# The first gather of expert rows also waits for a query weight

## The diff under test

In GpSimd's program, the gather of tile 0 waits for two things in place of one: the row numbers of batch 0, and the landing of `pq` 14, the last query weight but one. All later gathers come behind it in the same program. Nothing else differs.

```diff
             for g in range(LATE[0]):
                 if g == 0:
                     pool.wait_ge(rows_ready, 1)
+                    wait_landed(pool, "pq", KT - 2)
                 elif g == KEPT:
                     pool.wait_ge(rows_ready, 2)
                 wait_pair_free(pool, g)
```

## The program it belongs to

```python
q = (xb @ w_query).reshape(PEER_BLOCK, PEER_HEADS, 2, D_HALF)
s = jnp.einsum('thcd,ckd->thck', q, sub_keys).astype(jnp.float32)
top_s, top_i = lax.top_k(s, PEER_TOPK)
...
idx = i1 * N_KEYS + i2                       # 8 heads x 16 experts a token
g = jax.nn.softmax(best_s, axis=-1)
u = expert_u[idx]
a = jax.nn.gelu(jnp.einsum('thkd,td->thk', u, xb).astype(jnp.float32), approximate=False)
w = (g * a).astype(xb.dtype)
return jnp.einsum('thk,thkd->td', w, expert_v[idx])
```

## Baseline

| what | us |
|---|---|
| median of 3 runs | 432.52 (431.14 to 433.42) |
| span of the profiled execution, slowest core (7) | 427.5 |
| spans of the 8 cores | 422.2 to 427.5 |
| TensorE busy | 325.3 |
| VectorE busy | 207.4 |
| chain that ended last: waits for gathers (DMA) | 13% of the span |
| chain that ended last: VectorE | 13% |

### Profiler output for the unedited kernel

How to read it: one execution, slowest core, us unless ns; L and a number is a source line. 1 busy time by engine, 2 the same in 40 slices (tenths; PEclk the granted TensorE clock), 3 DMA queues, 4 the chain that set the end, 5 groups by cost and what they waited for, 6 DMA issues and landing times. The chain is left out here.

```text
span 427.5 us, 4960 instructions; the slowest of 8 cores (422.2 to 427.5 us)
## 1 busy us (share of the span) xinstructions
PE 325.3 (76%) x1975; PEld 146.4 (34%) x1975; DVE 207.4 (49%) x471; ACT 70.1 (16%) x181; POOL 56.6 (13%) x48
## 2 busy tenths in 40 slices
PE   3999999999978899967867719983866674575355
PEld 1444444444434554223323415541411221121123
DVE  5423000000461310130293399767799998568665
ACT  2532000000412200000030068300200110000002
POOL 2000000000000000000013002401223632312700
PEclk9999999999989755876675666886557766655668
DMA  8999999999999999999999999999978999999991
GB/s 237 323 341 343 334 345 343 334 344 339 343 335 338 338 337 343 324 343 343 343 337 352 345 345 345 342 343 343 322 273 279 320 337 333 350 344 346 349 346 75
DMA packets 16248, 139.95 MB, mean 327 GB/s; under 512 B 2087, under 2 KB 2471, under 8 KB 4281
## 3 DMA queue, kind: packets, MB, share of 16 engines
q1 hardware_dynamic: 10832, 75.77, 52.4%
q0 software_dynamic: 5056, 63.48, 43.0%
q10 hardware_dynamic: 336, 0.37, 0.4%
HBM read 142.99 MB, written 0.26 MB: 335 GB/s over the span
## 5 line engine op out<-in xcount | busy, mean ns | idle before, releaser
L416 POOL DMA_INDIRECT ring<-in_peer_uv,rows x30 | 43.8, 1461 | 334.6 <-DVE rows L1295 215.6
L827 PE MATMUL psum<-ring,hT 128*32 128x384 f32 x248 | 39.7, 727 | 30.3 <-DVE hT L1435 20.6
L1330 DVE SCALAR_TENSOR_TENSOR ring<-ring,keep,rows_sb 128x2048 f32<-128x2048 f32 x20 | 46.9, 2350 | 18.5 <-DMA ring<-in_peer_uv,rows 17.8
L1164 DVE COPY qp<-psum 128x512 f32<-128x512 f32 x1 | 0.7, 692 | 71.5 <-PE psum L513 71.5
L496 PE MATMUL psum<-ring,hT 128*128 128x512 f32 x64 | 34.9, 626 | 0.0
L1343 DVE SCALAR_TENSOR_TENSOR ring<-ring,psum 128x2048 f32<-128x2048 f32 x15 | 34.3, 2288 | 0.9 <-PE psum L809 0.4
L809 PE MATMUL psum<-rows_sb,ckv 32*128 32x512 f32 x96 | 21.7, 988 | 16.6 <-DVE ring L1343 16.0
L722 PE MATMUL psum<-ring,qpT 128*32 128x256 f32 x256 | 24.0, 528 | 12.8 <-DMA ring<-in_w_pq 12.2
L488 PE MATMUL psum<-ring,hT 128*64 128x512 f32 x128 | 31.5, 638 | 0.0
L1330 DVE SCALAR_TENSOR_TENSOR ring<-ring,rows_sb 128x2048 f32<-128x2048 f32 x12 | 27.3, 2286 | 2.7 <-PE psum L799 2.7
L996 ACT ACTIVATE acted<-dot 128x1 f32<-128x1 f32 (+1 forms) x32 | 6.6, 205 | 125.9 <-DVE ring L1343 73.8
(11 more groups left out here) (271 smaller groups left out, 434.8 us busy)
## 6 DMA issues: line engine op xcount, KB each, us to landing
ring<-in_w_ch SPq DMA_DIRECT2D x16, 1024.0 KB, 21.2
ring<-in_w_wo SPq DMA_DIRECT2D x16, 1024.0 KB, 24.6
ring<-in_w_pq SPq DMA_DIRECT2D x16, 1024.0 KB, 27.2
ring<-in_w_b SPq DMA_DIRECT2D x8, 1024.0 KB, 17.9
ring<-in_w_kvq SPq DMA_DIRECT2D x8, 960.0 KB, 19.3
ring<-in_w_uq SPq DMA_DIRECT2D x3, 768.0 KB, 14.4
ring<-in_x_all SPq DMA_DIRECT2D x2, 1024.0 KB, 8.9
ring<-in_w_uk SPq DMA_DIRECT2D x2, 1024.0 KB, 11.8
```

The lines of the kernel that those rows point to most:

```text
L416: pool.indirect_dma_start(o, None, source, bass.IndirectOffsetOnAxis(ap=index, axis=0), bounds_check=pieces * N_KEYS * N_KEYS - 1, oob_is_ ...
L827: mm(out_most[rows_of(j), :], mixing[:, g, :], v_part(g, j, 0, 3), start=False, stop=False)
L1330: ins = nc.vector.scalar_tensor_tensor(out=spare_slot if owner else slot("u", g), in0=slot("u", g), scalar=1.0 if g < KEPT else keep[:, g: ...
```

## Forecast, written ahead of the run

The prediction took DMA to bound the kernel from the first gather on. The hole at 312 to 322 us would shrink by about 3 us and the end with it: 432.5 - 3.0 = 429.5 us, range 427.5 to 431.8.

## Timing with the edit

Change in run time: +0.73%.

The changed kernel took 435.42 us (median of 9 runs) beside 431.71 us for the kernel before; the ratio of their times, taken here and below over undisturbed runs alone (so that it need not equal the quotient of the medians), is 1.0073, with a 95% interval of 1.0047 to 1.0099. It is slower by 0.7%, some 3.2 us. The forecast was 429.5 us.

A forecast was written before the change was run, and what follows sets the result against it.

The forecast's parts named there:

- the last query comes earlier: On TensorE: pq 15, alone on DMA, lands at about 230 to 231 us; the 2.68 us wait goes, about 3 us earlier.
- DMA stays busy while the gathers are held: From 222.04 to about 227 us: pq 15, 1 MB or 3 us at 345 GB/s, is still under way.
- its likeliest case: Whole kernel: tiles 12 and 15 go out near 294.5 and 315 us, and the time is 429.5 us.
- some 0.5 us: In the query weight loads: pq 14 may land this much earlier once the gathers are held.
- the gathers of tiles 0 to 5: Early gathers: land as before, with tile 5 at 266.8 us, and VectorE wanting it at about 268.
- the hole that was to be filled: DMA at 312 to 322 us, share 0.67, some 3.3 us lost; it shrinks by about 3 us.
- The other side: Early gathers: engines run dry about 2.5 us after pq 15, VectorE waits for tile 5; 434.5 us; slower by over 0.5%: 0.08.

## Review

### Why the prediction was wrong

**The main cause.** With the first gather held until the last query weight but one had landed, the DMA engines ran nearly dry on every core between the last weights and the first gathered bytes, and since DMA traffic sets the end of this kernel, the time went up by about as much: 3.7 us of DMA time lost between 222 and 242 us (mean share 0.82 of eight cores, 0.73 to 0.91, and 1.00 before), 3.2 us slower. Four kernels show it, the changed one and three others. With the first gather free and the second held in its place, DMA lost 0.1 us and the time was that of the kernel before (ratio 0.9998, interval 0.9956 to 1.0039), although the other early gathers still went out 6 us later than before; no core waited for a tile. With the first gather waiting for one weight earlier, 1.1 us and +1.5 us; for one weight later, 6.1 us and +5.8 us.

**Right: the last query comes earlier.** The prediction said that the last weight, no longer sharing DMA with the gathers, would be in time for TensorE behind four table steps. It was: the last query started 5.3 us after the one before it in the mean of eight cores, not 8.5 us, and the second pick of experts, counted from the row numbers of the first, came 2.9 us earlier, where about 3 had been forecast. The Trainium skill (DMA: Bandwidth & Descriptors, Queues, rings and completion order) says that an engine takes packets in turn from the queues that have work; that fits the delay before the change, when weights and gathers shared the engines and the last two weights were used 8.5 us apart; with no gather under way they landed 2.3 us apart.

**Wrong, and decisive: that DMA stays busy while the gathers are held, because the last query weight, 1 MB or 3 us, is still under way.** Two sizes in it were off. The first is what was left. When the last weight but one was seen, the last was nearly through: on the slowest core the windows from 228 us, about when the last weight but one was first used (228.49), show DMA shares of 0.47, 0.10 and 0.02, some 0.25 MB in all; by the DMA packets of the trace, 0.17 MB was left at that use, mean of eight cores (0.06 to 0.38), or 0.5 us at 345 GB/s, not 3. The second is the way to the first gathered bytes. GpSimd began its first gather 0.9 us after TensorE had begun to use that weight, and the first packet of the gather moved 2.5 us after that (mean of eight cores; on the slowest core from 229.43 to 232.4 us). So a gather issued on a landing brings bytes some 3.4 us after it, and what is still under way has to cover all of it. The prediction counted nothing for this way in its likeliest case. With the wait for one weight earlier about 1.0 MB, or 3 us, was left, and only 1.1 us of DMA time was lost. A smaller miss: the last weight but one came no earlier, where some 0.5 us had been allowed for; it was used 6.2 us behind the first row numbers, before the change 6.0.

The Trainium skill (DMA: Bandwidth & Descriptors, Anatomy of one DMA) gives about 2.0 us as the fixed cost of a DMA from GpSimd and puts most of it at the end, in confirming the last byte. By that breakdown the start is the small part. The traces differ for these gathers of 128 rows: with the change 1.9 to 3.3 us pass between the start of the instruction and its first packet, and the measurement decides.

**Wrong: that the gathers of tiles 0 to 5 (128 expert rows each, six of the seven early ones) should land as before, since the bytes ahead of them are the same.** The bytes are the same, the empty microseconds aren't. VectorE needs tile 5 ahead of the search. Seven of eight cores waited for it 1.9 to 4.2 us, where none had waited before, and counted from the first row numbers the mean core reached that tile 0.6 us later although its second pick had begun 2.9 us earlier. The earlier search had become a wait, and the row numbers for the later tiles came 1.0 us later, not 3 us earlier.

**Wrong: the hole that was to be filled.** The prediction took 3.3 us of idle DMA at 312 to 322 us from the slowest core (share 0.67). The other seven had 0.93 to 1.01 there. So the forecast gain rested on one core's lag in one execution. The gain did not come even where its condition was met: with the wait for one weight earlier the row numbers came 2.7 us earlier, the stretch from 312 to 322 us was full on all eight cores (0.98 to 1.01), and the kernel was 0.35% slower, by about what DMA lost early on.

**The other side was named but held too unlikely.** The prediction's way to a slower kernel, engines that run dry once the last weight is through, gave 434.5 us by this mechanism, with 2.5 us lost; it was 3.7 us. Slower by over 0.5% had a chance of 8%, and the range ended at 431.8 us.

**Open.** After the hole, from 242 to 300 us, the mean core moved 335 GB/s with the change and 343 before, at the same DMA share of 0.99; that is worth an estimated 1.4 us (58 us times 8 over 343). The stretch from 300 to 415 us ran at 341 instead of 334 GB/s. No run isolates either. Open too is what a later search costs: with the change kept and the last query held until tile 0 had landed, the row numbers came 2.2 us later than with the change and the time was 1.5 us longer, but the two intervals overlap.

### What to carry to other kernels

Where DMA traffic sets the end, a transfer held back to let another through pays only if what is still queued covers the whole way from the released wait to the new transfer's first bytes; here that was some 3.4 us, or 1.2 MB at 345 GB/s, and 0.17 MB was left. A landing that is waited for says little of the bytes behind it: the next load of the queue can be nearly through. If an order has to be forced, let one large transfer go ahead and hold the next; here that cost nothing measurable, and gained nothing either. Before moments of two profiles are compared, check them at a point that the change can't reach; here the two differed by 1.6 us there. Read a hole in the traffic on every core before counting on filling it.

### What the runs showed of the hardware

- From the start of the first gather's instruction on GpSimd to its first packet, 1.9 us passed on four cores and 3.0 to 3.3 us on the other four with the change (mean 2.5), and 1.8 to 3.4 us with the wait for the last weight (mean 2.1), with idle DMA engines. What makes the two sizes stays open.
- GpSimd started the gather 0.9 us after TensorE had started the matmuls that waited for the same landing (0.93 or 0.94 us on each of the eight cores).
- A landing is seen well after its traffic: with the wait for the last weight, GpSimd started 1.3 us after the last packet of the weights had ended, on each core, and DMA shares of 0.17, 0.17 and 0.04 stood in the microseconds from 228 to 231 us on core 2.
- The last two 1 MB weights, in one queue, landed 2.3 us apart in the mean of eight cores, not 3 us, the time that 1 MB takes at 345 GB/s; when the first of them was in use, all but 0.17 MB of the second had moved.
